# First two projection groups one after the other over six banks, with cached-key scores from the second group on

## What was changed

The first two groups go through the same code as the others, one after the other, all ten over six banks; so their weights come in chunks of four row tiles, and the queries of the first group are ready after it. TensorE spreads the first query rows from the second group on. VectorE takes ten tiles in the second group and up to nine in each later one, 81 in all; 15 are left behind the groups. Thirteen key tiles are loaded first: two in ring slots, seven in memory that is free until then (`early_v`, `early_a`, `early_b`), four more in ring slots after the input has been parked. Later loads are three after every fourth chunk, two after the others. GpSimd splits the second group's weights in place of VectorE; the squares of the mixer's input are made earlier on ScalarE and added up between GpSimd's updates; their sum over partitions is taken in the first group.

```diff
+TAKE_AT = (9, 18, 27, 36, 45, 54, 63, 72, 80)
+SPREAD_AT = {0: (1, 1), 1: (1, 2), 2: (2, 2), 3: (3, 1), 4: (4, 0), 5: (4, 6), 6: (5, 5), 7: (6, 4), 8: (7, 4),
+             9: (8, 0), 10: (8, 1), 11: (8, 2), 12: (8, 3), 13: (8, 4), 14: (8, 5), 15: (8, 6), 16: (8, 7), 17: (9, 0),
+             18: (9, 2), 19: (9, 2), 20: (9, 5), 21: (9, 5)}
+INSIDE = len(SPREAD_AT)
 K_SLOTS = 6
+FIRST_KEYS = 13
...
+def key_place(t):
+
+    if t < 2:
+        return "ring", t
+    if t < 9:
+        return "early", t - 2
+    return ("ring", t - 7) if t < FIRST_KEYS else ("ring", (t - FIRST_KEYS) % K_SLOTS)
+
+
+def key_user(t):
+
+    if t >= FIRST_KEYS + K_SLOTS:
+        return t - K_SLOTS
+    return t - FIRST_KEYS if t < FIRST_KEYS + 2 else t - FIRST_KEYS + 7
...
         def block_bank(g, j):
 
-            return 4 * g + j if g < 2 else (4 * (g - 2) + j) % 6
+            return (4 * g + j) % 6
...
-            for n in range(10):
+                if t >= FIRST_KEYS:
+                    sp.wait_ge(k_used, key_user(t) + 1)
+                load_tile(b, k, key_slot(t), key_loaded(t), sb_k, win_k, mem_k)
+
+            for n in range(8):
+                load_pair(CH_MEM + n, n, w_mem_kv[0], slice(0, 2))
+                if n == 4:
+                    sp.wait_ge(const_loaded, 16 * 10)
+                    sp.wait_ge(xl_ready["mem"], KT)
+                if n >= 4:
+                    load_keys(n - 4)
+            sp.wait_ge(unit_used, unit_of(CH_MEM))
+            for n in range(6):
                 load_in(n)
-            sp.wait_ge(const_loaded, 16 * 10)
-            sp.wait_ge(xl_ready["mem"], KT)
-            for t in range(2):
-                load_keys(t)
+                if n < 5:
+                    load_keys(n + 4)
             sp.wait_ge(squared["mix"], KT)
             sp.wait_ge(xl_ready["mix"], KT)
             sp.dma_start(x_park, xT[:].rearrange("p k t -> p (k t)")).then_inc(x_parked, 16)
-            for n in range(10, 12):
-                load_in(n)
-            sp.wait_ge(x_parked, 16)
-            for t in range(2, K_SLOTS):
-                load_keys(t)
-            t = K_SLOTS
-            for n in range(12, 44):
+            load_in(6)
+            sp.wait_ge(x_parked, 16)
+            for t in range(9, FIRST_KEYS):
+                load_keys(t)
+            load_in(7)
+            t = FIRST_KEYS
+            for n in range(8, 44):
                 load_in(n)
-                load_keys(t)
-                load_keys(t + 1)
-                t += 2
+                for _ in range(3 if n % 4 == 3 else 2):
+                    load_keys(t)
+                    t += 1
...
                 def free(j):
-                    pe.wait_ge(in_read, max(8, 4 * g + j - 5))
-                group(g * 8 + u_in, TOK, [block_bank(g, j) for j in range(4)], in_done, free)
+                    if g == 0:
+                        pe.wait_ge(memk_read, j + 1)
+                    elif g == 1 and j < 2:
+                        pe.wait_ge(memv_read, j + 1)
+                    else:
+                        pe.wait_ge(in_read, 4 * g + j - 5)
+
+                def spread_inside(c):
+                    if g == 0:
+                        pe.wait_ge(xl_ready["mix"], 2 * c + 2)
+                    if (g, c) == (0, 1):
+                        turn_memory_keys()
+                    if (g, c) == (0, 5):
+                        pe.wait_ge(mem_rows_made, 2)
+                        sum_partitions("mix", 6)
+                    for f, at in SPREAD_AT.items():
+                        if at == (g, c):
+                            spread(f)
+                group(g * 8 + u_in, TOK, [block_bank(g, j) for j in range(4)], in_done, free, spread_inside)
...
-            two_groups(u_in, TOK, (0, 4), (in_done, in_done), (lambda j: pe.wait_ge(memk_read, j + 1), values_read),
-                       xl_ready["mix"], lambda: sum_beside("mix"), turn_memory_keys)
-            spread(0)
-            spread(1)
-            for g in range(2, 10):
+            for g in range(10):
                 in_group(g)
-                spread(g)
...
-            for t in range(SB_TILES):
+            for t in range(TAKE_AT[8] + 1):
                 take_scores(t)
-                if t % 8 == 7:
-                    take_projection(2 + t // 8)
+                if t in TAKE_AT:
+                    take_projection(1 + TAKE_AT.index(t))
                 if t in ADD_AT:
                     add_turned(*divmod(ADD_AT.index(t), 2))
...
-            update("mix")
-            for k in range(KT):
-                add_square("mix", k, "post1")
+            update("mix", "post1")
...
-            pool.wait_ge(lo_made, u_in + 16 + AHEAD)
-            for c in range(16, 80):
+            pool.wait_ge(lo_made, u_in + 8 + AHEAD)
+            for c in range(8, 80):
                 split(u_in + c + AHEAD)
```

More of the change, by code:

```diff
@@ L53 @@
 TURNED_GROUPS = (2, 3, 5, 6)
-ADD_AT = (11, 13, 19, 21, 35, 37, 43, 45)
+ADD_AT = (22, 24, 31, 33, 49, 51, 58, 60)
+TAKE_AT = (9, 18, 27, 36, 45, 54, 63, 72, 80)
[3 more added lines that the diff above has]
+INSIDE = len(SPREAD_AT)
 WIN_PARTS = [(1920, 1, 128), (0, 16, 96), (1536, 4, 96)]
@@ L72, in key_tile, with key_fill @@
     return (t, MEM_TILE) if t < DEC else ((t - DEC) // 3, PAGES // 2 + (t - DEC) % 3)
+def key_place(t):
[8 more added lines that the diff above has]
+    return t - FIRST_KEYS if t < FIRST_KEYS + 2 else t - FIRST_KEYS + 7
+def key_fill(t):
+    return 1 if t < FIRST_KEYS else (t - FIRST_KEYS) // K_SLOTS + 2
 def value_tile(t):
@@ L206, in decoder_step @@
             mask_far = sb("mask_far", [P, 2, SEQ], F32, part)
+        with ExitStack() as part:
+            early_a = sb("early_a", [P, 2, 1024], F32, part)
+            sb("first_keys_kept", [P, 1120], F32, part)
+            early_b = sb("early_b", [P, 2, 1024], F32, part)
         kv = sb("kv", [P, 24, TOK])
@@ L210, in decoder_step @@
             mem_space = sb("mem_space", [P, KT, N_MEM], F32, part)
+        with ExitStack() as part:
+            early_v = sb("early_v", [P, 3, 1024], F32, part)
         with ExitStack() as part:
@@ L264, in decoder_step @@
         k_loaded = [sem(f"k_loaded{i}") for i in range(K_SLOTS)]
+        early_loaded = [sem(f"early_loaded{i}") for i in range(2)]
         v_loaded = [sem(f"v_loaded{i}") for i in range(V_SLOTS)]
@@ L299, in raw_unit, with key_loaded, key_count @@
             chunk, n = divmod(c, 2)
-            beside = CH_IN <= chunk < CH_IN + 8 or CH_OUT <= chunk < CH_OUT + 8
+            beside = CH_OUT <= chunk < CH_OUT + 8
             return raw[:, chunk % RAW_SLOTS, n:4:2] if beside else raw[:, chunk % RAW_SLOTS, 2 * n:2 * n + 2]
         def key_slot(t):
-            s = t % K_SLOTS
-            return head_space[:, 1024 * s:1024 * s + 1024] if s < 2 else k_cache[:, s - 2]
+            kind, n = key_place(t)
+            if kind == "early":
+                return early_v[:, n] if n < 3 else early_a[:, n - 3] if n < 5 else early_b[:, n - 5]
+            return head_space[:, 1024 * n:1024 * n + 1024] if n < 2 else k_cache[:, n - 2]
+        def key_loaded(t):
+            kind, n = key_place(t)
+            return early_loaded[n >= 3] if kind == "early" else k_loaded[n]
+        def key_count(t):
+            kind, n = key_place(t)
+            return 32 * key_fill(t) if kind == "ring" else 32 * 3 if n < 3 else 32 * 4
         def value_slot(t):
@@ L317, in block_bank, with window_bank @@
         def block_bank(g, j):
-            return 4 * g + j if g < 2 else (4 * (g - 2) + j) % 6
+            return (4 * g + j) % 6
+        def window_bank(b, a):
+            return (2 if b % 2 == 1 and b >= 3 else 6) + a
         def is_sb(h):
@@ L417, in _ @@
             ffn(0, CH_FFN1)
-            for n in range(8):
-                load_pair(CH_MEM + n, n, w_mem_kv[0], slice(0, 2))
             win_ = w_in[0].rearrange("(k p) n -> p k n", p=P)
@@ L425, in load_in @@
                 g, c = divmod(n, 4)
-                if n < 8:
-                    load_neighbours(CH_IN + n, n, w_in[0], IN_GROUPS[0])
-                    return
                 if 40 <= n < 48:
@@ L456, in load_keys @@
                 b, k = key_tile(t)
-                if t >= K_SLOTS:
-                    sp.wait_ge(k_used, t - K_SLOTS + 1)
-                load_tile(b, k, key_slot(t), k_loaded[t % K_SLOTS], sb_k, win_k, mem_k)
-            for n in range(10):
+                if t >= FIRST_KEYS:
[10 more added lines that the diff above has]
+            for n in range(6):
                 load_in(n)
-            sp.wait_ge(const_loaded, 16 * 10)
-            sp.wait_ge(xl_ready["mem"], KT)
-            for t in range(2):
-                load_keys(t)
+                if n < 5:
+                    load_keys(n + 4)
             sp.wait_ge(squared["mix"], KT)
@@ L527, in group @@
                 for c in range(8):
-                    if c == 5 and between is not None:
-                        between()
+                    if between is not None:
```

(35 more changed lines are left out.)

## What the kernel has to compute

```
q/k/v = premix(x) @ w_in            # 2048 -> 5120: ten groups of 512 columns
mem K/V = rms_norm(mem) @ w_mem_kv
# sample rows: each of 8 reads 2048 cached stick-breaking keys (4 heads, 16 pages),
# 3 dilated windows of cached keys (8 heads) and 256 memory keys (4 heads)
z = q . k / sqrt(128);  weights from z;  o = weights @ cached values
x = x + postm(concat(norm(o_win), norm(o_sb), norm(o_mem)) @ w_out)
```

## Baseline

| what | value |
|---|---|
| time, median of 3 runs | 2225.07 us (2220.13 to 2225.96) |
| the profiled execution's own time | 2226.81 us |
| its span | 2225.0 us |
| PE busy | 2137.6 us (96%) |
| DVE busy | 1328.9 us (60%) |
| DMA moved | 459.27 MB, mean 206 GB/s |
| last block of the projections read | 1097.91 us |

### Profiler output for the unedited kernel

The page is one execution under the profiler, slowest core; times in us unless marked ns, Lnnn a source line. Parts: engine busy times, 40 slices in busy tenths (PEclk is TensorE's granted clock), DMA queues, the critical chain, the costliest instruction groups (busy, mean ns, idle before and its releaser), DMA issues.

```text
span 2225.0 us, 41421 instructions
## 1 busy us (share of the span) xinstructions
PE 2137.6 (96%) x16828; PEld 2039.5 (92%) x16828; DVE 1328.9 (60%) x3206; ACT 925.1 (42%) x1187; POOL 414.8 (19%) x349
## 2 busy tenths in 40 slices
PE   8999999999999999999959879899999999999999
PEld 8999999999999999999943339799999999999998
DVE  7555555555555686768694436675555555555555
ACT  4544443444343455334323414454434344343445
POOL 6100000000000043577611101440000000000001
PEclk9999999999999999999989989999999999999999
DMA  8455555555555456999999975355555555555552
GB/s 292 170 184 174 186 171 185 175 183 177 185 175 188 172 171 223 331 357 338 325 301 333 312 210 171 134 178 182 181 180 173 188 185 175 187 174 189 173 174 92
DMA packets 221889, 459.27 MB, mean 206 GB/s; under 512 B 11601, under 2 KB 12754, under 8 KB 220930
## 3 DMA queue, kind: packets, MB, share of 16 engines
q1 hardware_dynamic: 220226, 452.32, 60.0%
q0 software_dynamic: 1472, 4.29, 0.5%
HBM read 447.95 MB, written 8.62 MB: 205 GB/s over the span
## 4 chain that ended last, share of the span: by engine, by line
PE 51%; DMA 4%; DVE 3%; SPq 1%; issue 0%; ACT 0%; POOL 0%; DVEq 0%; POOLq 0%; ACTq 0%
PE ps L518 16%; PE ps L519 16%; PE ps L520 16%; DMA v_cache<-win_v 2%; DVE k_cache L1515 1%; PE ps L823 1%; DMA v_cache<-sb_v 1%; PE ps L698 1%; DMA late_values<-sb_v 1%; DVE head_space L1515 1%; PE ps L796 0%; SPq L443 0%; POOL acc L1824 0%; SPq L442 0%; PE ps L764 0%
## 5 line engine op out<-in xcount | busy, mean ns | idle before, releaser
L1304 DVE TENSOR_TENSOR wl<-raw,wh 128x1024 fp32r<-128x1024 f32 x592 | 732.5, 1242 | 698.8 <-ACT wh L931 698.1
L931 ACT ACTIVATE wh<-raw 128x1024 fp32r<-128x1024 f32 x656 | 691.7, 1059 | 1013.7 <-PE ps L520 990.8
L518 PE MATMUL ps<-xh,wh 128*128 128x264 f32 (+1 forms) x3776 | 1079.7, 286 | 19.4 <-DVE xl L1316 11.1
L519 PE MATMUL ps<-xl,wh 128*128 128x264 f32 (+1 forms) x3776 | 1077.3, 285 | 0.0
L520 PE MATMUL ps<-xh,wl 128*128 128x264 f32 (+1 forms) x3776 | 1076.7, 285 | 0.0
L518 PEld LDWEIGHTS ps<-xh,wh 128*128 128x128 f32 x3776 | 716.5, 190 | 22.3 <-issue 10.8
L519 PEld LDWEIGHTS ps<-xl,wh 128*128 128x128 f32 x3776 | 715.1, 189 | 0.2
L520 PEld LDWEIGHTS ps<-xh,wl 128*128 128x128 f32 x3776 | 713.5, 189 | 0.0
L520 PE MATMUL ps<-hh,wl 128*128 128x264 f32 x1408 | 400.2, 284 | 0.0
L518 PE MATMUL ps<-hh,wh 128*128 128x264 f32 x1408 | 400.2, 284 | 0.0
L519 PE MATMUL ps<-hl,wh 128*128 128x264 f32 x1408 | 400.1, 284 | 0.0
(11 more groups left out here) (259 smaller groups left out, 1111.1 us busy)
## 6 DMA issues: line engine op xcount, KB each, us to landing
raw<-w_gu SPq DMA_DIRECT2D x176, 1024.0 KB, 4.9
raw<-w_down SPq DMA_DIRECT2D x88, 1024.0 KB, 5.0
raw<-w_in SPq DMA_DIRECT2D x40, 1024.0 KB, 7.7
v_cache<-sb_v SPq DMA_DIRECT2D x90, 256.0 KB
k_cache<-sb_k SPq DMA_DIRECT2D x84, 256.0 KB
raw<-w_out SPq DMA_DIRECT2D x16, 1024.0 KB, 5.3
head_space<-sb_k SPq DMA_DIRECT2D x44, 256.0 KB
late_values<-sb_v SPq DMA_DIRECT2D x38, 256.0 KB
```

Of the source, the lines that this page charges most:

```text
L518: pe.matmul(out, w_hi, rh(k0 + kk), start=first and kk == 0, stop=False)
L519: pe.matmul(out, w_hi, rl(k0 + kk), start=False, stop=False)
L931: act.activation(wh[:, c % UNIT_SLOTS], raw_unit(c), ACT.Copy).then_inc(hi_made, 1)
L1304: dve.tensor_tensor(wl[:, c % UNIT_SLOTS], raw_unit(c), wh[:, c % UNIT_SLOTS].bitcast(F32), ALU.subtract).then_inc(lo_made, 1)
```

## Expected

Bounds: TensorE and DMA in the groups, then VectorE, then DMA for value tiles. VectorE's 28 us gain, capped by DMA at about 22, with about 3 us of stretch offset by the first groups, gave 2203 us, range 2192 to 2215.

## Measured

Change in run time: +1.8%.

The kernel takes 2264.35 us (median of 4 runs, 2262.63 to 2273.53) where the kernel before takes 2225.52 us beside it: a ratio of 1.018, 95% interval 1.0162 to 1.0198. It is slower by about 39 us; 22 us less had been forecast. The profiled execution has a span of 2260.9 us, against 2225.0 us.

What follows compares the result with a forecast made beforehand.

Steps and rivals of the forecast that it cites:

- So what counts is how early key bytes move: Before the third group: some 15 more key tiles moved, 7.9 MB, which at 362 GB/s is 22 us.
- the groups stretch by only 0.3 us each: Projection groups: nine tiles and four 1 MB chunks are 8.9 MB, 24.6 us at 362 GB/s; about 3 us lost in all.
- 7.9 MB: Forecast of extra key bytes moved when the third group begins, some 15 tiles.
- The way to the other side: Groups: waiting key loads starve TensorE by over 3 us in each of nine, first group stalls; about 2234 us, chance 0.05.
- The DMA side caps that at about 22 us: End of the mixer: the DMA engines limit the 28 us VectorE gain to about 22 us.
- 17 x 1.65 = 28 us less: Behind the groups: VectorE has 15 tiles left instead of 32, at about 1.65 us each, before the value weights are ready.
- the single first groups: First groups: run singly, they save about 3 us in the joint wait before the third group.
- The room ahead of the groups: Just before the groups the DMA engines have room: 107 GB/s at 850 us, 228 at 870 us, against 362 later.
- The value stage: End of the mixer: the value stage keeps its length.

## Looking back

### Why the prediction was wrong

**The main cause.** The change moved the key loads ahead in the one queue that also carries the weights. A key load that waits for a slot holds up every weight chunk behind it, and the slot comes free only when VectorE has scored an older tile, some of them only after the blocks of the group that TensorE is just computing. So the chunks came late, ScalarE waited 140.8 us for them between 880 and 1115 us where no such wait had stood before, TensorE ran dry (34.3 of 40 us busy from 960 us on), and a late group made the next scores late in turn. With the key loads put three chunks later in the queue, and nothing else changed, the kernel took 2229.69 us instead of 2264.35 us: 35 of the 39 us. With the key loads put three chunks sooner in the old kernel, and nothing else of the change, it took 2275.62 us instead of 2226.01 us.

**"So what counts is how early key bytes move": the step that failed.** The prediction took the DMA engines to be full in the groups and at the end of the mixer, so that every byte moved early would be won, and let the groups stretch by only 0.3 us each. It read that from a share of 1.00 and asked how many bytes could move, not who issues them and what the queue waits for. Some bytes did move early (353 GB/s at 870 us where there had been 228; by 900 us 3.4 MB more, from the mean rates of 242 and 214 GB/s over 120 us, where 7.9 MB had been forecast), and then the queue stood: no chunk was issued between 891.2 and 911.1 us. The DMA share in the groups fell to 0.91 between 960 and 1000 us, and to 0.71 between 1020 and 1040 us. The groups stretched by 4.7 us each.

The Trainium skill, Perfetto Trace Analysis, section What "DMA-bound" means, names three things that a DMA-bound kernel can be bound on: DMA engines, the issuing sequencer, SBUF reads. The trace shows neither of the first two as the limit: the DMA share fell to 0.71, and the issuing queue stood waiting, 110.5 us of it for scores of VectorE. Of SBUF reads it shows nothing.

**The way to the other side was named, and given 1 in 20.** The prediction said that key loads waiting ahead of weights could starve TensorE by over 3 us in each of nine groups, with a stall in the first group, for about 2234 us. The key loads did starve TensorE, in this way. The size was larger: from the second group's read to the last, the eight groups took 234 us (907.7 to 1142.0) instead of 197 us, 4.7 us more in each. The chance was set without counting the order of the queue. It can be read from the code: in the old kernel, the first chunk of the fourth group stands behind no key load that waits, in the new one behind a load that waits for sixteen scored tiles, six of them of the group just running.

**"The DMA side caps that at about 22 us": bandwidth was not what cost the time.** With that order mended, the DMA engines moved a mean of 366 GB/s from 960 to 1060 us beside a full TensorE, and 384 GB/s in the best 20 us, where the prediction had reckoned with 362. The Trainium skill, Perfetto Trace Analysis, section Roofline, says that a single active core can pull more than its share of 358 GB/s; these windows agree, with 384 GB/s in one of 20 us.

**The early bytes were not kept.** In the kernel with the key loads three chunks later, where the weights were in time again, the DMA engines were 7.6 MB ahead of the kernel before at 1060 us, close to the 7.9 MB of the forecast. By 1160 us the lead was gone: from 1060 us on they moved 23.1 MB instead of 31.3, the queue waited 64.2 us (30.1 before) for scores that free key slots, and the last value tile landed at 1310.7 instead of 1309.7 us. Key tiles have six slots by then and value tiles ten, so bytes can run ahead of the scores and of the weights of the cached keys only that far: with more spreads and scores put ahead, the first value tiles went out 20 us sooner and the last landed only 3 us sooner. That more slots would have kept the lead is not shown; no run had them.

**"17 x 1.65 = 28 us less" behind the groups.** The prediction took VectorE's remaining tiles to set the pace there. VectorE did have 17 tiles less there, but the stretch from the last block to the exponentials took 63.8 us instead of 64.5 us, with one idle time of 27.07 us for a query row. Part of that was the queue again: ScalarE waited 9.46 and 4.24 us for chunks of the output weights ahead of its row copies. With the key loads three chunks later the same idle time was 18.21 us and the stretch took 52.7 us, 12 us less instead of 28. Other work remains in it: TensorE turns 18 blocks of keys and values into rows, ScalarE copies them and makes a softplus in between, and VectorE's order holds 13 tiles behind that. Putting four query rows ahead of the row turns left it at 52.8 us; putting all of them and seven more tiles ahead left it at 54.2 us, since the row turns then came later. So with 15 tiles left this stretch isn't set by when VectorE takes its tiles. That its row turns and copies bound it fits these runs (the exponentials come 15 to 21 us after the last row copy in all of them), but no run without them was made, and this stays open.

**Two terms were left out or had the wrong sign.** The prediction let the single first groups save about 3 us; they cost 6.7 us (the second group was read at 907.7 instead of 901.0 us). From the first matmul of the first group to that mark it took 53.7 us in both kernels, so nothing was saved, and the first matmul came 6.8 us later (854.05 instead of 847.26 us). TensorE had waited 5.10 us (2.50 before) for VectorE's copies of the memory keys. Between 840 and 850 us GpSimd was busy for 9.71 of 10 us (1.87 before) with updates and the sums of squares that the change puts between them; that this held up VectorE is not shown by a run of its own. And each query row that TensorE spreads over the partitions takes 0.89 us. Twelve of them moved from behind the groups, where TensorE had gaps, into groups in which TensorE is the limit: about 11 us by that price, an estimate. With the key loads three chunks later the eight groups took 205.4 us instead of 196.9 us, 8.5 us more. By these marks the two costs, 6 and 8.5 us, use up the 12 us that were won behind the groups, and that kernel stood at 1.0019 of the old one (1.0006 to 1.0032).

**What was right.** The room ahead of the groups was there, and TensorE does set the pace of the groups as long as weights are early. The value stage, forecast to keep its length, took 141 us instead of 147.

### What to carry to other kernels

When one queue carries two streams, count for each load what it waits for and which loads of the other stream stand behind it: a prefetch that is put further ahead, with the same number of slots, does not load sooner once the slots are full, but waits at the head of the queue. Read the queue's own waits beside the DMA share. Their total for the other engine is no sign by itself: 52.1 us before, 110.5 us after, and still 83.9 us with the weights in time again. The sign here was that the queue stopped waiting for free slots of the stream that sets the pace (41.8 us before, 1.3 us after, 27.4 us with the weights in time). And work taken off an engine behind a stage is worth only what it was alone on the path for, while work put into the bounding engine's stage costs its full price.

### What the runs showed that was not expected

- The order of a queue, without a byte or an operation more, was worth 50 us in the kernel before (2226.01 to 2275.62 us, 11.8 us of one wait for the parked input included) and 35 us in the kernel after.
- With the key loads three chunks later the DMA engines moved 384 GB/s over 20 us beside a full TensorE, above the 362 GB/s that looked like the limit; the kernel before had reached 379 GB/s from 880 to 900 us, beside a TensorE that was idle for 2.8 us.
- TensorE's granted clock was 1.00 (2.4 GHz throughout) from 960 to 1000 us in the kernel before, and a mean of 0.91 in the kernel after, where TensorE had idle times for missing weights: some of that stretch was at the lower level (1.2 GHz). TensorE ran 256 matmuls in 34.3 busy us there, against 332 in 40 us before; at the earlier pace they would have taken 30.8 us, so by this estimate the lower clock cost about 3.5 us on top of the 5.7 us of idle time.
